# The query stage by block, with the first unit's choice made in it

### What is the reference?

```python
def block(xb):                                   # 128 tokens of h2
    qv = (xb @ w_query).reshape(128, 8, 2, 128)
    s = einsum('thsd,hskd->thsk', qv, keys)      # 128 keys for each half
    sv, si = top_k(s, 16)
    cand = sv[:, :, 0, :, None] + sv[:, :, 1, None, :]
    cidx = si[:, :, 0, :, None] * 128 + si[:, :, 1, None, :]
    fv, fi = top_k(cand.reshape(128, 8, 256), 16)
    eidx = take_along_axis(cidx.reshape(128, 8, 256), fi, axis=-1)
    g = softmax(fv)
    u = expert_down[eidx]                        # 16 rows of 1024 for each token and head
    act = gelu(einsum('thkd,td->thk', u, xb)) * g
    return einsum('thk,thkd->td', act, expert_up[eidx])
```

### What does the change do?

- The query stage takes block 1's share of w_out in pieces, between the turning of the keys, the queries and the scores of block 0. It makes queries and scores of heads 0 and 1 for block 0 alone.
- The first unit's choice (`choose`, the old `topk` body, now a function) runs in the query stage on VectorE, between block 0's norm and block 1's norm. The constants of the expert stage (zeros, selector, counting numbers) are made by GpSimd in the query stage.
- The expert stage turns block 1's h2 and makes its queries and scores for heads 0 and 1. SyncE stores block 1's h2 there, and waits for block 1's head 0 queries before it loads the first w_in piece, whose slot holds head 0's w_query.
- The first gather of the expert stage is released by `sem_inc` at its start. The first up gather also waits for the store of h2 and its turning, whose rows it overwrites.

```diff
 # query stage, ScalarE
+            keep_queries(0)
+            keep_scores(0)
+            keep_queries(1)
+            keep_scores(1)
+            act.wait_ge(s_nmax, 1)
+            S.activation(C.w[0], C.fv, ACT.Exp, bias=C.ssum[:, 1:2], accum_out=C.ssum[:, 0:1]).then_inc(s_exp, 1)
             norm(1)
 # query stage, TensorE
+            out(0, range(KD))
+            out(1, range(0, 3))
             pe.wait_ge(s_k, 16)
...
+            out(1, range(3, 4))
             pe.wait_ge(s_w[0], 16)
...
             queries(0)
+            out(1, range(4, 5))
+            score(0)
+            out(1, range(5, KD))
+            pe.wait_ge(s_w[1], 16)
             queries(1)
+            score(1)
 # query stage, VectorE, inside "for b in range(2)"
+                if b == 0:
+                    sample(2)
+                    dve.wait_ge(s_nine, 32)
...
+                    dve.wait_ge(s_srd, 1)
+                    choose(nc, dve, C, integers, [Q.scores(0, s) for s in range(2)], C.efb[0][:, 0, :], C.w[0],
+                           s_nmax, s_exp, 1)
+                    V.tensor_copy(integers["expert0"], C.efb[0][:, 0, :]).then_inc(s_top, 1)
 # expert stage, SyncE
+            sp.dma_start(keep_d[HA:HA + P, :], h2_one).then_inc(t_h2w, 16)
+            sp.wait_ge(t_oneq, 2)
             for p in range(1, 16):
                 load(p)
 # expert stage, GpSimd, in gather_up
+                if n == 0:
+                    pool.wait_ge(t_h2w, 16)
+                    pool.wait_ge(t_one, 2)
+                    pool.sem_inc(s_gatep, 1)
 # expert stage, ScalarE, first beat
+                for half in range(2):
+                    act.wait_ge(t_one, half + 1)
+                    SE.activation(Q.h2T[:, 4 * half:4 * half + 4, P:HA],
+                                  ps[:, 2 + half, :].rearrange("p (k t) -> p k t", k=4), ACT.Copy).then_inc(t_onerd, 1)
+                for t in range(2):
+                    act.wait_ge(t_oneq, t + 1)
+                    SE.activation(Q.qT[t][:, P:HA], ps[:, 2 + t, 0:P], ACT.Copy).then_inc(t_oneqrd, 1)
+                act.wait_ge(t_ones, 1)
+                SE.activation(mem(Q.blocks[1], 2 * NK), ps[:, 4, 0:2 * NK], ACT.Copy).then_inc(t_onesrd, 1)
                 SE.activation(tail[:, :, 3:11], kept.raw_s, ACT.Copy)
 # expert stage, TensorE, first beat
+                for half in range(2):
+                    for k in range(4):
+                        kk = 4 * half + k
+                        last = nc.tensor.transpose(ps[:, 2 + half, k * P:(k + 1) * P], h2_one[:, kk * P:(kk + 1) * P], ident)
+                    last.then_inc(t_one, 1)
+                pe.wait_ge(t_onerd, 2)
+                for t in range(2):
+                    for k in range(KD):
+                        last = mm(ps[:, 2 + t, 0:P], Q.ring[0][:, k, t * P:(t + 1) * P], Q.h2T[:, k, P:HA],
+                                  start=(k == 0), stop=(k == KD - 1))
+                    last.then_inc(t_oneq, 1)
...
                 for j in range(2):
-                    product("q", 1, j, Q.h2T, HA)
+                    product("q", 1, j, Q.h2T[:, :, P:HA], P)
 # expert stage, VectorE
-            dve.wait_ge(s_const, 1)
-            done(V.tensor_copy(iota, iotai))
-            topk(0)
+            dve.sem_inc(s_top, 1)
+            dve.sem_inc(s_nmax, 1)
             topk(1)
```

More of the change, by code:

```diff
@@ L1657, in store, with __init__, take @@
         return nc.scalar.activation(self.mem(b + 2 * h * NK, 2 * NK), ps[:, 4, 2 * NK:4 * NK], ACT.Copy)
-def stage_query(nc, mem, sem, ps, A, O, mod_d, keep_d, scale_d):
+GATE = 8
+LAG = 4
+VR = 8
+class Choice:
+    def __init__(self, mem):
+        M = Map.Z
+        def take(*shape, rows=P):
+            nonlocal M
+            M += int(np.prod(shape))
+            return mem(M - int(np.prod(shape)), *shape, rows=rows)
+        self.Z = take(4, 8, 32)
+        self.sel = take(2 * PH, NS, rows=NS)
+        self.pick = take(NS)
+        self.s_rep = take(2, NK)
+        self.val, self.idxf = take(2, TOPK), take(2, TOPK)
+        self.cand, self.crep = take(TOPK, TOPK), take(TOPK, TOPK)
+        self.fij = take(2, TOPK)
+        self.oh = take(2 * TOPK, TOPK)
+        self.r01 = take(2, TOPK)
+        self.efb = [take(2, TOPK) for _ in range(2)]
+        self.actb = [take(2, TOPK) for _ in range(2)]
+        self.iota = take(TOPK)
+        self.fv = take(TOPK)
+        self.w = [take(TOPK) for _ in range(2)]
+        self.ssum = take(8)
+        self.dots = [take(GATE) for _ in range(2)]
+        self.gel = [take(GATE) for _ in range(2)]
+        self.acts = take(GATE)
+        self.sdiag = take(GATE, NS)
+        self.stat, self.rstd = take(1), take(1)
+        self.stat3, self.rstd3 = take(3), take(3)
+        self.tail = take(NCV, 11)
+        assert M <= Map.W, M
@@ new lines, in choose, with done, top16 @@
+def choose(nc, dve, C, integers, scores, ef, w, s_nmax, s_exp, nth):
+    V = nc.vector
+    tt, ts, stt = V.tensor_tensor, V.tensor_scalar, V.scalar_tensor_tensor
+    kix, fix, fiju = (integers[n] for n in ("keys", "pairs", "halves"))
+    val, idxf, cand, crep, fij, oh, r01, fv, ssum = C.val, C.idxf, C.cand, C.crep, C.fij, C.oh, C.r01, C.fv, C.ssum
+    def done(ins):
+        dve.drain()
+    def top16(vals, index, src, rep):
+        done(V.max(vals[:, 0:8], src))
+        V.max_index(index[:, 0:8], vals[:, 0:8], src)
+        done(V.match_replace(rep, vals[:, 0:8], src, NEG))
+        done(V.max(vals[:, 8:16], rep))
+        V.max_index(index[:, 8:16], vals[:, 8:16], rep)
+    for s in range(2):
+        top16(val[:, s, :], kix[:, s * TOPK:(s + 1) * TOPK], scores[s], C.s_rep[:, s, :])
+    dve.drain()
+    done(tt(cand, val[:, 0, :].unsqueeze(2).to_broadcast([P, TOPK, TOPK]),
+            val[:, 1, :].unsqueeze(1).to_broadcast([P, TOPK, TOPK]), ALU.add))
+    flat = cand.rearrange("p a b -> p (a b)")
+    top16(fv, fix, flat, crep.rearrange("p a b -> p (a b)"))
+    ts(ssum[:, 1:2], fv[:, 0:1], -1.0, None, ALU.mult).then_inc(s_nmax, 1)
+    dve.drain()
+    ts(fiju[:, 0:TOPK], fix, 4, None, ALU.logical_shift_right)
+    ts(fiju[:, TOPK:2 * TOPK], fix, TOPK - 1, None, ALU.bitwise_and)
+    done(V.tensor_copy(idxf.rearrange("p s k -> p (s k)"), kix))
+    done(V.tensor_copy(fij.rearrange("p s k -> p (s k)"), fiju))
+    fl = fij.rearrange("p s k -> p (s k)")
+    done(tt(oh, fl.unsqueeze(2).to_broadcast([P, 2 * TOPK, TOPK]),
+            C.iota.unsqueeze(1).to_broadcast([P, 2 * TOPK, TOPK]), ALU.is_equal))
+    o4 = oh.rearrange("p (s k) m -> p s k m", s=2)
+    done(tt(o4, o4, idxf.unsqueeze(2).to_broadcast([P, 2, TOPK, TOPK]), ALU.mult))
+    done(V.tensor_reduce(r01.rearrange("p s k -> p (s k)"), oh, AX_X, ALU.add))
+    done(stt(out=ef, in0=r01[:, 0, :], scalar=float(NK), in1=r01[:, 1, :], op0=ALU.mult, op1=ALU.add))
+    dve.wait_ge(s_exp, nth)
+    done(V.reciprocal(ssum[:, 2:3], ssum[:, 0:1]))
+    ts(w, w, ssum[:, 2:3], None, ALU.mult)
@@ L1662, in stage_query @@
+def stage_query(nc, mem, sem, ps, A, O, mod_d, keep_d, scale_d, integers):
     mg = mem(Map.MG, KD, HW)
@@ L1671, in stage_query @@
     kn = mem(Map.ROWS + D, 2 * PH, P)
-    scale9, g9 = mem(Map.ROWS + 3 * D, D, rows=NC_ROWS), mem(Map.Z, D, rows=NC_ROWS)
-    stat, rstd = mem(Map.SMALL, 2), mem(Map.SMALL + 2, 2)
+    scale9, g9 = mem(Map.ROWS + 3 * D, D, rows=NC_ROWS), mem(Map.SC + D, D, rows=NC_ROWS)
+    C = Choice(mem)
+    stat, rstd = C.tail[:, 0, 0:2], C.tail[:, 0, 2:4]
     hb = ps[:, 6:8, :].rearrange("p a n -> p (a n)")
@@ L1683, in stage_query @@
     s_s, s_srd, s_s9, s_kept, s_dve = (sem("qy_" + n) for n in ("s", "srd", "s9", "kept", "dve"))
-    hparts = [(b, half) for b in range(2) for half in range(2)]
+    s_pc, s_const, s_nmax, s_exp, s_top = (sem("qy_" + n) for n in ("pc", "const", "nmax", "exp", "top"))
     with nc.Block() as block:
@@ L1708, in _ @@
             store(1)
[L1709 to L1712, removed]
             store(2)
@@ L1715, in _ @@
             sp.dma_start(scale_d, scale9).then_inc(s_kept, 16)
-            sp.wait_ge(s_kept, 48)
+            sp.wait_ge(s_x1, 2)
+            sp.dma_start(keep_d[0:HA, :].rearrange("(b p) d -> p b d", p=P), x1).then_inc(s_kept, 16)
+            sp.wait_ge(s_kept, 32)
             sp.wait_ge(s_st, 48)
+        @block.gpsimd
+        def _(pool):
+            G = nc.gpsimd
+            link = Link(pool, s_pc)
+            G.iota(integers["counting"], pattern=[[1, TOPK]], base=0, channel_multiplier=0).then_inc(s_const, 1)
+            link(G.memset(C.Z, 0.0))
+            link(G.memset(C.sel, 0.0))
+            link(G.affine_select(out=C.sel, in_=C.sel, compare_op=ALU.not_equal, fill=1.0, base=0,
+                                 pattern=[[0, 2 * PH], [-1, NS]], channel_multiplier=1))
         @block.scalar
@@ L1730, in norm @@
                 S.activation(rstd[:, b:b + 1], stat[:, b:b + 1], ACT.Sqrt).then_inc(s_rt, 1)
[L1732 to L1744, removed]
             norm(0)
-            tokens(0)
             for i in range(4):
```

(144 more changed lines are left out.)

### What does the profiler show before the change?

How to read it: one execution, slowest core, us unless ns; L and a number is a source line. 1 busy time by engine, 2 the same in 40 slices (tenths; PEclk the granted TensorE clock), 3 DMA queues, 4 the chain that set the end, 5 groups by cost and what they waited for, 6 DMA issues and landing times.

```text
span 1990.0 us, 20832 instructions
## 1 busy us (share of the span) xinstructions
PE 1199.8 (60%) x6615; PEld 707.2 (36%) x6615; DVE 1385.0 (70%) x3361; ACT 424.6 (21%) x906; POOL 1060.8 (53%) x1104
## 2 busy tenths in 40 slices
PE   5989898986797776775567468623224232232333
PEld 2756567745565454443244245400001000000000
DVE  3999865868795555788766775677777767777541
ACT  4113344512342212342100212111111010110000
POOL 1022221004466555667665655767776777777773
PEclk9999999998898888788688779866667556566567
DMA  9465665778999999999999999999999999999996
GB/s 302 125 217 199 211 213 153 254 238 293 366 393 402 398 399 395 406 394 403 405 395 400 375 399 392 398 409 410 387 409 378 407 409 409 410 409 409 409 409 245
DMA packets 260711, 698.21 MB, mean 351 GB/s; under 512 B 23839, under 2 KB 109975, under 8 KB 259247
## 3 DMA queue, kind: packets, MB, share of 16 engines
q0 software_dynamic: 149760, 545.33, 69.4%
q1 hardware_dynamic: 109730, 151.02, 22.5%
q10 hardware_dynamic: 1112, 0.53, 0.1%
HBM read 687.83 MB, written 9.10 MB: 350 GB/s over the span
## 4 chain that ended last, share of the span: by engine, by line
DMA 24%; POOL 20%; PE 12%; issue 12%; DVE 8%; DVEq 1%; ACT 1%; POOLq 0%; ACTq 0%
DMA arena<-in_expert_up_dram,rows 17%; POOL arena L2193 10%; POOL arena L2170 10%; DMA arena<-in_expert_down_dram,expert 6%; PE ps L2515 5%; PE ps L2547 5%; DVE arena L2854 4%; DMA arena<-in_w_branch_b_dram 1%; PE ps L2523 1%; PE ps L2726 1%; DMA arena<-in_expert_up_dram,sample 1%; PE ps L1641 0%; DVEq L2795 0%; DVE arena L2802 0%; DVE arena L2801 0%
## 5 line engine op out<-in xcount | busy, mean ns | idle before, releaser
L2854 DVE CUSTOM_DVE_ANT_0 arena<-arena,ps 128x1024 f32<-128x1024 f32 x512 | 611.8, 1219 | 276.2 <-DMA arena<-in_expert_down_dram,expert 265.8
L2515 PE MATMUL ps<-arena 128*32 128x512 f32 x2048 | 366.1, 849 | 628.1 <-DMA arena<-in_expert_up_dram,rows 628.1
L2193 POOL DMA_INDIRECT arena<-in_expert_up_dram,rows x512 | 490.8, 959 | 309.8 <-PE ps L2515 145.1
L2170 POOL DMA_INDIRECT arena<-in_expert_down_dram,expert x512 | 491.9, 961 | 194.5 <-issue 142.8
L2515 PEld LDWEIGHTS ps<-arena 128*32 128x32 f32 x2048 | 74.6, 136 | 851.9 <-issue 850.0
L2547 PE MATMUL ps<-arena 128*128 128x264 f32 (+1 forms) x1344 | 326.5, 402 | 32.3 <-ACT arena L2252 14.8
L2547 PEld LDWEIGHTS ps<-arena 128*128 128x128 f32 x1344 | 263.0, 199 | 103.3 <-issue 23.1
L2213 ACT ACTIVATE arena<-arena 128x8 f32<-128x8 f32 x65 | 13.5, 208 | 576.4 <-DVE arena L2854 576.3
L745 PE MATMUL ps<-arena 128*128 128x256 f32 (+1 forms) x544 | 132.4, 399 | 0.8 <-ACT arena L556 0.8
L485 POOL TENSOR_TENSOR arena<-arena 128x512 f32<-128x512 f32 x16 | 20.5, 1282 | 189.6 <-DVE arena L1115 181.7
L745 PEld LDWEIGHTS ps<-arena 128*128 128x128 f32 x544 | 104.3, 196 | 31.5 <-issue 14.0
(11 more groups left out here) (476 smaller groups left out, 1763.8 us busy)
## 6 DMA issues: line engine op xcount, KB each, us to landing
arena<-in_w_in_dram SPq DMA_DIRECT2D x42, 1024.0 KB, 12.6
arena<-in_w_ada_dram SPq DMA_DIRECT2D x32, 512.0 KB, 6.2
arena<-in_w_query_dram SPq DMA_DIRECT2D x16, 1024.0 KB, 18.2
arena<-in_w_ada_dram SPq DMA_DIRECT2D x8, 1024.0 KB, 18.6
arena<-in_w_ada_final_dram SPq DMA_DIRECT2D x16, 512.0 KB, 4.9
arena<-in_w_branch_b_dram SPq DMA_DIRECT2D x8, 1024.0 KB, 14.2
arena<-in_expert_down_dram,expert POOLq DMA_INDIRECT x512, 12.3
arena<-in_expert_up_dram,rows POOLq DMA_INDIRECT x512, 12.2
```

The costliest lines, as they stand in the source:

```text
L2170: G.indirect_dma_start(U[i], None, down, bass.IndirectOffsetOnAxis(ap=at, axis=0))\
L2193: G.indirect_dma_start(V_at(n, j), None, up, bass.IndirectOffsetOnAxis(ap=at, axis=0))\
L2515: last = mm(ps[32 * j:32 * j + 32, c, :], Z[:, j, m, :], V_at(n, 4 * half + j)[:, c * 512:(c + 1) * 512], start=(p % 4 == 0 and m == 0), s ...
L2854: V.tensor_tensor_reduce(U[i], U[i], row, 1.0, 0.0, ALU.mult, ALU.add, dots[n % 2][:, j:j + 1]).then_inc(s_uused, 1)
```

### How fast was the old version?

| | |
|---|---|
| time, median of 3 | 1992.75 us (1991.78 to 1998.01) |
| profiled execution | 1991.73 us, span 1990.0 us |
| busy: DVE, PE, POOL, ACT | 1385.0, 1199.8, 1060.8, 424.6 us |
| DMA | 698.21 MB, mean 351 GB/s |
| DMA in slices 9 to 12 of 40 (49.75 us each, from 398 us) | 254, 293, 366, 393 GB/s |
| DMA from slice 12 to the last but one | 375 to 410 GB/s |

### Did it help?

About level: a run takes 0.47% more time than it did.

| | before | after |
|---|---|---|
| median | 1998.01 us (7 runs, 1991.78 to 2000.43) | 2005.64 us (7 runs, 2003.50 to 2011.17) |
| ratio after / before | | 1.0047 (95% interval 1.0030 to 1.0064) |
| span of the profiled execution | 1990.0 us | 2001.8 us |

0.47% is about 9.4 us. The ratio is an estimate over all runs and not the quotient of the two medians, which are 7.6 us apart. The kernel before took 1992.75 us in the three runs that the prediction started from and 1998.01 us in seven, so differences and ratios are used from here on, not absolute times: the forecast of 1999 us is read as 6.3 us more.

The account below looks back on a forecast made before the run. The prediction took a serial start-up, then the gathers, to bound the kernel. A second expert write at 483 instead of 476.73 us added 6.3 us to 1992.75, giving 1999 us, range 1990 to 2007.

Parts of the forecast that it names:

- What the change brings: Query stage ends near 459 us, not 452.4; the expert stage's first gather comes about 7 us earlier.
- That this is not what sets the end: Start of expert stage: first w_in piece, issued only near 465.5 us, lands at 477 and delays the second unit's choice.
- ScalarE's order as the catch: Expert stage: eviction of the first x tile stands ahead of the second unit's exp, for which the choice waits.
- The size of the delay: Second expert write: piece landing at 477, plus 3.5 us tile, plus 2.5 us, gives 483 against 476.73.
- That the delay passes to the end one to one: After the second expert write, the products carry 6.3 us on to the up gathers and so to the total time.
- The strongest way to the other side: Piece lands within 6 us, query stage ends at 456: second write near 472, time 1988 us; faster given 0.12.

### Why the direction was right and the size too small

The main cause: the first w_in piece of the expert stage can be asked for only once block 1's head 0 queries are made, since its slot holds their weights, and the exp of the second unit stands behind that piece's tile on ScalarE. By then the gathers are in flight, and the piece took 14.2 us to land instead of the 5.2 us of the kernel before, which asked for it ahead of them. VectorE stood still 20.50 us for that exp and GpSimd 20.61 us behind it. With the piece put into a free slot at once the changed kernel took 1.0006 times the time before instead of 1.0047; with the pieces held back in the kernel before, and nothing else of the change, it took 1.0078.

- **What the change brings: right.** The query stage was forecast to end near 459 instead of 452.4 us and the gathers to start about 7 us earlier. The expert stage's first matrix work came at 458.18, and the gathers started at 459.16 instead of 466.54, 7.4 us earlier, of which 1.5 us is an earlier start of the whole query stage in this trace; counted from its first w_out product it is 5.9 us.
- **That this is not what sets the end: right.** The prediction named ScalarE's order as the catch. The chain of the changed kernel goes exactly that way: piece, tile, eviction, exp, expert write.
- **The size of the delay: too small, and the step that failed.** The sum was 477 + 3.5 + 2.5 = 483 for the second expert write, 6.3 us behind the old 476.73, and so 6.3 us of time. The write came at 489.32, 12.6 us behind. The piece landed at 480.3, not 477. It was asked for at 466.08 (465.5 in the forecast) and took 14.21 us; the 12.6 us taken for it was the median of all such pieces in the kernel before, and even 465.5 + 12.6 gives 478.1, so 1.1 us was lost in the forecast's own sum. The landing goes with what is asked for ahead of it: the first piece landed in 5.2 to 6.5 us where it was asked for ahead of the first gather (kernel before, and changed kernel with the piece in a free slot, alone and with the other two moves), and in 14.0 to 14.7 us where it was asked for behind it (changed kernel, the same with the exp ahead, and kernel before with its pieces held back). The tile took 5.66 us, not 3.5. Eviction, exp and write took 3.3 us, not 2.5, with 1.28 us of table load among them that the kernel before did not pay there.
- **The tile's price has to be read together with the wait ahead of it.** Columns of the stretches: us, busy time of TensorE, its weight loads, VectorE, ScalarE and GpSimd, then granted TensorE clock, DMA share, GB/s. The changed kernel:

```profile
466.00:472.00 6.00, 5.02 (x41) 4.62 (x40) 2.12 (x4) 1.66 (x7) 4.65 (x5) 1.00 0.98 344
480.00:486.00 6.00, 5.66 (x17) 4.71 (x18) 0.00 (x0) 0.00 (x0) 0.00 (x0) 0.64 0.93 296
486.00:492.80 6.80, 6.80 (x32) 5.71 (x31) 3.87 (x10) 4.02 (x7) 0.32 (x1) 1.00 0.33 104
```

TensorE had waited 8.50 us for the piece. The granted clock was 1.00 (2.4 GHz) ahead of the wait and 0.64 in the tile behind it, so most of that tile ran at the 1.2 GHz level; the next two tiles were at 1.00 again and took 3.4 us each. The 10.53 us for three tiles that the forecast divided by three came from a stretch without a wait. The Trainium skill, "TensorE: Matmul & The Clock Gate", Part 1, says that an idle array is set to half its clock and gets it back once it is busy; these rows agree. The table load agrees with the Trainium skill, "ScalarE: Activation LUTs", "What ACT_TABLE_LOAD costs", which gives about 1283 ns for the load.
- **That the delay passes to the end one to one: wrong, by a part.** Counted from the query stage the delay was 14.0 us at the second write, 11.4 us at the fourth and 9.4 us in the time. With the pieces held back in the kernel before it was 19.2 us at the second write and 15.6 us in the time. The two misses have opposite signs, and only so did the forecast of +6.3 us stay near +9.4 us: that is luck.
- **The strongest way to the other side: it would not have come about either.** It set the second write near 472 and the time at 1988 us if the piece landed within 6 us and the query stage ended at 456; by the forecast's own terms that is 474.5 and not 472. With the piece early alone (6.4 us to land) the second write was still 3.3 us later than before against the stage. With the piece early, the exp moved ahead and the turning of the expert numbers moved ahead, it came 2.1 us earlier, not 5, and the ratio was 0.9995. Two costs of the move were left out: the longer first beat, behind which VectorE waited 4.38 us, and the next weight pieces, which were asked for later too. Whether the early gathers would be worth anything without these costs no run shows.

### What carries over to other kernels?

A start that comes earlier is worth what the next thing in order lets through: find for each buffer and each engine that the moved work uses what stands behind it in program order, here a weight piece in the same slot and an exp behind that piece's eviction. Read the landing time of a transfer from what is asked for ahead of it, not from the median of its line. And price a matmul that follows a wait at the clock that it gets behind the wait.

### What was not expected of the hardware?

- A 1 MB weight piece asked for behind the first indirect gathers took 14.2 us (changed kernel) and 14.7 us (pieces held back) from issue to use; asked for ahead of them the same piece landed in 5.2 to 6.5 us. A bit later the chain of the kernel with all three moves has 25.3 and 29.6 us for one piece, while the DMA engines moved 392 GB/s in the mean (478 to 541 us). The Trainium skill, "DMA: Bandwidth & Descriptors", "Queues, rings and completion order", says that each DMA engine takes turns between its rings, a packet at a time; the long landings beside the gathers fit this, but no run here separates the turns from the queue's own backlog.
- 32 query matmuls of 128 columns took 3.73 us in the query stage and 5.24 us at the start of the expert stage, where the granted clock was 0.64 after 11.34 us without matrix work around the change of stages. Here the work that moved across the boundary was dearer behind it.
